# A two-layer hybrid trunk on one core: a room of its own for the third weight split, squares added on VectorE, an earlier first tile, and a new order in the long convolution and the attention

**Profiler page.** The page is one execution under the profiler, slowest core; times in us unless marked ns, Lnnn a source line. Parts: engine busy times, 40 slices in busy tenths (PEclk is TensorE's granted clock), DMA queues, the critical chain, the costliest instruction groups (busy, mean ns, idle before and its releaser), DMA issues.

```text
span 3252.6 us, 54706 instructions
## 1 busy us (share of the span) xinstructions
PE 3020.7 (93%) x20800; PEld 2824.1 (87%) x20800; DVE 1388.2 (43%) x2240; ACT 781.2 (24%) x1607; POOL 1442.5 (44%) x1106
## 2 busy tenths in 40 slices
...
DMA packets 79697, 287.12 MB, mean 88 GB/s; under 512 B 8322, under 2 KB 8324, under 8 KB 77572
## 3 DMA queue, kind: packets, MB, share of 16 engines
...
q10 hardware_dynamic: 1588, 9.10, 0.8%
...
HBM read 253.35 MB, written 30.93 MB: 87 GB/s over the span
## 4 chain that ended last, share of the span: by engine, by line
PE 76%; DVE 10%; POOLq 4%; issue 3%; DVEq 2%; ACT 1%; POOL 1%; DMA 1%; ACTq 0%; SPq 0%
PE ps_G L751 36%; PE ps_GPM L751 23%; POOLq L2403 2%; DVE outs L1914 2%; PE ps_GPM L849 2%; DVE outs L2037 2%; PE ps_M L878 1%; POOLq L2468 1%; DVE outs L2014 1%; PE ps_M L1142 1%; PE ps_M L1167 1%; PE ps_M L1017 1%; PE ps_M L1240 1%; POOLq L2401 1%; PE ps_M L1033 1%
## 5 line engine op out<-in xcount | busy, mean ns | idle before, releaser
L2400 POOL CAST w_hi<-ring 128x1024 fp32r<-128x1024 f32 x304 | 322.3, 1060 | 1565.3 <-PE ps_G L751 702.6
L2402 POOL TENSOR_TENSOR w_lo<-ring,w_hi 128x1024 fp32r<-128x1024 f32 x304 | 755.0, 2484 | 45.4 <-issue 1.0
L751 PE MATMUL ps_G<-x_hi,w_hi 128*128 128x320 f32 x1728 | 559.4, 324 | 27.4 <-POOLq L2403 12.4
L751 PE MATMUL ps_G<-x_hi,w_lo 128*128 128x320 f32 x1728 | 538.9, 312 | 0.0
L751 PE MATMUL ps_G<-h_lo,w_hi 128*128 128x320 f32 x1600 | 499.8, 312 | 0.0
L751 PEld LDWEIGHTS ps_G<-x_hi,w_hi 128*128 128x128 f32 x1728 | 330.3, 191 | 40.0 <-issue 21.5
L751 PE MATMUL ps_G<-room_o,w_hi 128*128 128x320 f32 x1248 | 328.1, 313 | 12.6 <-DVE room_o L1867 6.7
L751 PEld LDWEIGHTS ps_G<-x_hi,w_lo 128*128 128x128 f32 x1728 | 329.4, 191 | 0.0
L751 PE MATMUL ps_GPM<-room_o,w_hi 128*128 128x320 f32 x1248 | 324.9, 311 | 0.0
L751 PEld LDWEIGHTS ps_G<-h_lo,w_hi 128*128 128x128 f32 x1600 | 306.4, 191 | 1.9 <-issue 1.9
L751 PE MATMUL ps_G<-room_a,w_hi 128*128 128x320 f32 x960 | 223.6, 322 | 36.7 <-POOLq L2403 36.7
...
## 6 DMA issues: line engine op xcount, KB each, us to landing
...
```

Source lines behind the costliest of these rows:

```text
L751: m = pe.matmul(ap, w[wi][:, k, n0:n0 + width], acts[ai][k][:, a:b], start=(k == 0 and i == 0), stop=(k == chunks - 1 and i == 2))
L2400: nc.gpsimd.tensor_copy(hi, raw)
L2402: nc.gpsimd.tensor_tensor(wlo[:, slot * UNIT:(slot + 1) * UNIT], raw, hi.bitcast(F32), ALU.subtract)
```

**Old kernel.**

- median of 3 runs: 3254.38 us
- the profiled execution: 3254.38 us
- its span in the trace: 3252.6 us (1.8 us lie around it)
- PE busy: 3020.7 us, 93%
- POOL, DVE, ACT busy: 1442.5, 1388.2, 781.2 us
- mean granted clock of PE: 0.971 of full speed
- read from and written to HBM: 253.35 MB, 30.93 MB; 87 GB/s over the span
- the chain that ended last: PE 76%, DVE 10%, POOL's queue 4%

**Task.**

```python
for l in range(2):
    sh1, sc1, g1, sh2, sc2, g2 = split(cond @ w_mod + b_mod, 6)      # per channel, from the conditioning
    h = rmsnorm(x, norm1_g) * (1 + sc1) + sh1
    p = h @ w_in                                                     # all projections of three mixers
    o_a = gated_deltanet(...)              # 4 heads, chunks of 64
    o_b = differential_attention(...)      # 4 heads, two softmax maps: a = p[0] - lam * p[1]; o = a @ v
    o_c = hyena(...)                       # gv = v * x1; y = irfft(rfft(gv) * rfft(filter)); (y + gv * d) * x0
    x = x + g1 * ((sig(g_a) * (o_a @ w_br_a) + sig(g_b) * (o_b @ w_br_b) + sig(g_c) * (o_c @ w_br_c)) @ w_out)
    gate, up = split(rmsnorm(x, norm2_g) * (1 + sc2) + sh2 @ w_ffn_in)
    x = x + g2 * ((silu(gate) * up) @ w_ffn_out)
y = rmsnorm(x, final_g)                    # rmsnorm(x, g) = x / sqrt(mean(x * x) + 1e-6) * g
```

**Change tried.** In the order of the program: (a) the start is reordered, on PE and on SP; tile 0 is begun on chunks 0 to 3 after two of the four groups. (b) Unit 2 of the first step of A, `out`, f1_0, f2_0, f2_1 and f2_2 has a third room for `w_hi`, so that its split doesn't wait for a used unit; the second step of f2 makes its tiles one by one. (c) DVE adds the squares of chunks 1 to 6 to those of chunk 0, and PE sums two chunks, once, at the end (10 matmuls, 20 passes). (d) x is saved in three pieces. (e) In attention DVE combines a block before it takes the next maxima, and PE's projection pieces are cut around the turns. (f) In the long convolution the order of the spectra, of the inverse transform and of DVE's folds changes.

```diff
+FILTER_FIRST, FILTER_LAST = (0, 1, 2, 6, 7), (3, 4, 5)
+SIGNAL_ORDER = (0, 3, 1, 4, 2, 5, 6, 7)
...
+        third = rounded("w_hi_third", "sc", 2304, UNIT)
...
+        pieces = [(0, 4), (4, 6), (6, KC)]
+        x_saved = [sig_(f"x_saved_{first}", 16) for first, _ in pieces]
...
             for i in range(FIRST_MOD // 4):
                 sp.dma_start(first_units[i], MODS[i]).then_inc(first_in[i], 16)
                 if i == 1:
-                    sp.dma_start(par[:, :], PARAMS[0]).then_inc(par_in.sem, 16)
-            sp.sem_inc(unit_used, RAW)
-            for s in range(RAW):
-                sp.sem_inc(landed[s], 16)
-                sp.dma_start(rv[:, s, :], W[RAW + s]).then_inc(landed[s], 16)
+                    first_unit(0)
+                    first_unit(1)
+            first_unit(2)
+            sp.dma_start(par[:, :], PARAMS[0]).then_inc(par_in.sem, 16)
+            first_unit(3)
...
-                    for half in range(2):
-                        sp.wait_ge(layer_done.sem, layer_done.at(L - 1, 4 * half + 4))
-                        sp.dma_start(XS[:, 4 * half:4 * half + 4, :], xv[:, 4 * half:4 * half + 4, :]
-                                     ).then_inc(x_saved.sem, 16)
+                    for saved, (a, b) in zip(x_saved, pieces):
+                        sp.wait_ge(layer_done.sem, layer_done.at(L - 1, b))
+                        sp.dma_start(XS[:, a:b, :], xv[:, a:b, :]).then_inc(saved.sem, 16)
...
+                    one_product(phase, t, layer, step, acts, chunks, room=third if ready is not None and t == 2 else None)
...
-            def sum_squares(phase, layer, ks):
-                ap, fl, fr, n = turn(phase, "ss", layer)
-                for k in ks:
-                    if k == 0:
-                        pe.wait_ge(fr, n)
-                    pe.wait_ge(sq_ready.sem, sq_ready.at(layer, (0 if phase == "norm1" else KC) + k + 1))
+            def sum_squares(phase, layer):
+                ap, fl = fill(phase, "ss", layer)
+                pe.wait_ge(sq_added.sem, sq_added.at(layer, 1 if phase == "norm1" else 2))
+                for k in (0, KC - 1):
+                    if k:
+                        pe.wait_ge(sq_ready.sem, sq_ready.at(layer, (KC if phase == "norm1" else 2 * KC)))
                     for c in range(NCH):
                         m = pe.matmul(ap[:, c:c + 1], hv[:, k, c * P:(c + 1) * P], ones[:, 0:1],
                                       start=(k == 0 and c == 0), stop=(k == KC - 1 and c == NCH - 1))
-                    if k == KC - 1:
-                        m.then_inc(fl, 1)
+                m.then_inc(fl, 1)
...
+            def first_products():
+                chains = []
+                def tile_over(t, ks):
+                    w, tile, fl_a, fl_b = chains[t]
+                    for k in ks:
+                        pe.wait_ge(h_split.sem, h_split.at(0, k + 1))
+                        by_parts(tile[:, 0:HALF], w, 0, h_m, 0, HALF, KC, fl_a, ks=(k,))
+                        m = by_parts(tile[:, HALF:NT], w, 0, h_m, HALF, NT, KC, fl_b, ks=(k,))
+                    return m
+                for t in range(2):
+                    w = parts("A", t, 0, 0)
+                    _, fl_b = fill("A", f"t{t}_b", 0, 0)
+                    _, fl_a = fill("A", f"t{t}_a", 0, 0)
+                    chains.append((w, over_banks[t], fl_a, fl_b))
+                    tile_over(t, range(4))
+                    if t == 0:
+                        first_group(2)
+                        first_group(3)
+                for k in range(4, KC):
+                    for t in range(2):
+                        m = tile_over(t, (k,))
+                        if k == KC - 1:
+                            m.then_inc(unit_used, 1)
+                one_product("A", 2, 0, 0, h_m, room=third)
+                one_product("A", 3, 0, 0, h_m)
+            first_group(0)
+            sum_squares("norm1", 0)
+            first_group(1)
+            rms_spread("norm1", 0)
...
-                    job("attn", 3, "a", L, hd)
+                    job("attn", 3, "a", L, hd, range(0, 4))
                     transposed(3)
+                    job("attn", 3, "a", L, hd, range(4, KC))
...
+                    job("attn", 3, "b", L, hd, range(0, 3))
                     pe.wait_ge(at_copied.sem, at_copied.at(Q, 9))
                     ap, fl = f("o_p")
                     pe.matmul(ap[:, 0:P], vall[:, 5, :], aTp, start=True, stop=True).then_inc(fl, 1)
-                    job("attn", 3, "b", L, hd)
+                    job("attn", 3, "b", L, hd, range(3, KC))
...
+                spectra("hysin", "H", folded, 0, FILTER_LAST)
                 pe.wait_ge(gvtok.sem, gvtok.at(L, 4))
-                spectra("hydft", "X", tok, 4)
+                spectra("hydft", "X", tok, 4, SIGNAL_ORDER)
                 pe.wait_ge(inv_in.sem, inv_in.at(L, 16))
-                for j in range(4):
-                    ap, fl = fill("hydft", f"y_s{j}", L)
-                    for i in range(6):
-                        if j == 0 and i < 3:
+                for pairs in ((0, 1), (2,)):
+                    for j in range(4):
+                        name = f"y_s{j}"
+                        ap, fl = fill("hydft", name, L) if pairs[0] == 0 else turn("hydft", name, L)[0:2]
+                        for i in pairs:
                             pe.wait_ge(xprod.sem, xprod.at(L, i + 1))
-                        odd = i // 3
-                        m = pe.matmul(ap[:, odd * HALF_S:(odd + 1) * HALF_S], Ys[:, i, j * P:(j + 1) * P],
-                                      inv[:, i * HALF_S:(i + 1) * HALF_S], start=(i % 3 == 0), stop=(i % 3 == 2))
-                    m.then_inc(fl, 1)
+                            for odd in range(2):
+                                m = pe.matmul(ap[:, odd * HALF_S:(odd + 1) * HALF_S], Ys[:, 3 * odd + i, j * P:(j + 1) * P],
+                                              inv[:, (3 * odd + i) * HALF_S:(3 * odd + i + 1) * HALF_S],
+                                              start=(i == 0 and odd == 0), stop=(i == 2 and odd == 1))
+                        if pairs[0] == 2:
+                            m.then_inc(fl, 1)
...
+                    def residual_tiles(i):
+                        if i == 0:
+                            late_product(f"f2_{g}", L, i, n, L * (FT // 2) + ((first + n) // 2))
+                        for t in range(2 * (1 - i), 4):
+                            one_product(f"f2_{g}", t, L, i, act_f, n, room=third if (i, t) == (0, 2) else None)
+                    for i in range(2):
+                        residual_tiles(i)
+                sum_squares("norm1", L + 1)
...
+                    if k0 == 0:
+                        for saved, (a, _) in zip(x_saved, pieces):
+                            if k == a:
+                                act.wait_ge(saved.sem, saved.at(layer, 16))
...
-                        job("attn", (1, 1, 2, 2, 3)[qb], "ababa"[qb], L, hd)
-                        if 1 <= qb <= 4:
+                        if qb < 4:
+                            job("attn", (1, 1, 2, 2)[qb], "abab"[qb], L, hd)
+                        if qb:
                             turned(qb - 1)
+                    job("attn", 3, "a", L, hd)
...
+            def add_square(phase, layer, k):
+                if 0 < k < KC - 1:
+                    dve.wait_ge(sq_ready.sem, sq_ready.at(layer, (0 if phase == "norm1" else KC) + k + 1))
+                    tt(hv[:, 0, :], hv[:, 0, :], hv[:, k, :], ALU.add)
+                    dve.drain()
+                    if k == KC - 2:
+                        dve.sem_inc(sq_added.sem, 1)
...
+                        if k == 4 and late is not None:
+                            low(k - 1)
+                            late[0]()
                         for q, (a, b) in enumerate(((0, NS), (NS, NT))):
                             m = stt(hv[:, k, a:b], xv[:, k, a:b], gainv[:, i, k, q:q + 1], rstd[:, a:b], ALU.mult, ALU.mult)
                         m.then_inc(hnorm.sem, 1)
                         if k == 4 and late is not None:
-                            late()
-                        if k:
+                            late[1]()
+                        elif k:
                             low(k - 1)
...
                     for qb in range(1, 5):
+                        combine(qb - 1)
                         maxima(qb)
-                        combine(qb - 1)
...
+                dve.wait_ge(spec_ready.sem, spec_ready.at(L, 8))
...
+                            add_square(*norm, 4 * step + t)
...
-                    pool.wait_ge(unit_used, step * len(kinds) + (base - 1 if used is None else at + used))
+                    if room is None:
+                        pool.wait_ge(unit_used, step * len(kinds) + (base - 1 if used is None else at + used))
                     pool.sem_inc(passed, 1)
-                    hi = whi[:, to * UNIT:(to + 1) * UNIT]
```

(9 more changed lines are left out.)

186 lines of the change are left out of this document (95 added, 91 removed).

**After the run.** The edit saved 4.1% of the run time.

| | before | after |
|---|---|---|
| median | 3255.61 us | 3121.27 us (3117.89 to 3126.93, 4 runs) |
| ratio after to before | | 0.9588, 95% interval 0.9571 to 0.9606 |
| the profiled execution | 3254.38 us | 3122.87 us |
| its span | 3252.6 us | 3121.1 us |
| mean granted clock of PE | 0.971 | 0.983 |

The forecast was 3132 us, with a range of 3100 to 3180; the kernel is 4.1% faster. The two profiled executions are 131.5 us apart. The first part of the page of the changed kernel answers to the earlier trace rows: busy time, share of the span and instructions.

A forecast was written before the change was run, and what follows sets the result against it. PE, busy 93% of the span, was taken as the bound, with waits and low-clock stretches to remove. Terms 15 + 55 + 16 + 2 + 27 + 7 = 122 from 3254.4 give 3132 us; range 3100 to 3180.

The forecast's parts named there:

- The start: Start: shorter sum of squares, groups 2 and 3 moved, earlier weights bring tile 2 to about 57; −15 us (9 to 21).
- The third room: Weight products: a room for unit 2's split removes PE's waits for POOL and slow tiles behind; −55 us (41 to 58).
- 14.6 us of slow tiles: Within the third room's gain: tiles of out, f1_0, f2_0, f2_1 and f2_2 lose this behind the waits.
- The squares: Out and last f2: DVE's additions save PE 1.12 us per tile, 16 tiles; −16 us (11 to 18).
- The save: Ahead of layer 1's first tile: a shorter last transfer of x cuts PE's 6.4 us wait; −2 us (0 to 4).
- Attention: Attention: earlier combination and cut projection pieces remove waits of 28.7 us and slow stretches of 10; −27 us (18 to 37).
- The long convolution: Long convolution: earlier folds and gv, reordered spectra, y in two passes, 3.5 us per layer; −7 us (2 to 14).
- R1: Rival: waits go, but the clock does not come back and slow stretches are lost elsewhere; 3157 us; chance 0.17.
- R4: Rival: unit 3, split two rooms later, makes PE wait in unit 2's place; 3187 us; chance 0.06.
- R2: Rival: in attention DVE is the limit, its combination meeting POOL's split; 6 of 27 us remain; 3153 us; chance 0.13.
- R3: Rival: in attention combinations delay maxima, exponentials and scores, 4.3 us at each of 32; 3295 us; chance 0.03.
- signs of being wrong: Forecast wrong if PE's idle time falls by less than 70 us or moves to a wait not among the rows.

The follow-up runs named there:

- e5: The changed kernel, but PE makes modulation groups 2 and 3 ahead of tile 0 instead of behind its first four chunks; 3119.5 us.
- e1: The changed kernel, but unit 2 of each first step goes back to one of the two rooms and waits for a used unit; 3160.8 us.
- e2: The changed kernel, but in out and the last f2 PE sums every chunk's squares itself and DVE adds none there; 3141.5 us.
- e6: The changed kernel, but x is saved in two transfers of four chunks again; 3114.5 us in one run.
- e13: The changed kernel with both attention edits undone, the combination's place and the cut projection pieces; 3149.8 us.
- e3: The changed kernel, but in attention DVE takes a block's maxima first and combines the block before behind them; cut pieces stay; 3137.3 us.
- e8: The changed kernel, but DVE again waits for the filter's norm ahead of the folds and gv in the long convolution; 3134.4 us.
- e11: The changed kernel with the rooms of out's first step shifted by one, unit 1 taking the third room; 3129.1 us.

**Why the prediction was right, point by point.**

- **The start (−15).** Tile 2 came at 61.58 in the profiled execution, 58.4 to 60.7 in eight others and 55 in two, against 57. The groups' place, one of the three parts that it named, was worth nothing (e5).
- **The third room (−55).** 39.5 by e1, and 9 us of waits in the second steps of f2_0 and f2_1. The choice near the upper end was right for the idle time, for the reason given. The 14.6 us of slow tiles were put down to these waits, and that holds only in part: with the waits back, the tiles of out and f2_2, 10 of the 14.6, stay fast (e1), and two of f2_2's four had no wait ahead of them. Missed: the wait was to fall under 12 us and is 15.1; besides out's two there are three of 2.0 to 2.4 in Z and C, which the kernel before has too and the prediction didn't set aside.
- **The squares (−16, 11 to 18).** e2 gives 20. The cover on DVE held, though an addition took 2.54 us and not 0.89. The 5 us for 20 passes at the start's clock don't follow from its rows (14.76 × 20/80 = 3.7); they are not in the sum.
- **The save (−2).** 2.65 measured, but by another step: the prediction put it to the length of the last transfer, and e6 shows that it is the waiting piece by piece.
- **Attention (−27).** The two stretches lost 19.2 and 8.8, and e13 gives back 17.5 and 4.5; the shifted piece adds 1.3 to each of the four. The turns' 17.9 us of waits went, as forecast, in both layers. But the step that makes of them a gain, "Moving it forward gives the turn of block qb−1 those 2 us", failed for layer 1: there the scores pay what the turns gain (e3). The 10 us of slow stretches were not the waits': in e13 the waits are back and the clock is 1.00.
- **The long convolution (−7).** The gap of 3.8 per layer went (e8). The rest, the reordering, gave nothing: PE's waits behind the first spectrum were 1.63 + 2.08 + 2.96 = 6.7 us in the kernel before and are 1.27 + 1.22 + 6.15 = 8.6. From the first spectrum to out's first tile it takes 145.5 and 145.3 us, before 144.6 in both layers. What was late next was DVE's chain, which the prediction named but did not price.
- **The rivals.** R1 is refuted as a whole, by the clock, 0.971 to 0.983; its doubt that the slow stretches hang on the waits was right in out, f2_2 and the attention. R4 is refuted: no wait ahead of a unit 3. R2 did not take layer 0's gain, but its cause, the meeting with the split, is in layer 1's attention and in e11. R3's price was 1.9 us at one block per head of layer 1, not 4.3 at each.
- **Its signs of being wrong.** Both that the prediction names came. PE's idle time fell by 65.6 us, less than 70, and 12.3 us of it moved to DVE's merge, which is not among the rows. The time came out since busy time fell by 65.9. Some 28 of these are sums that PE no longer makes (16 × 1.12, and 14.76 to 4.31 us at the start); the other 38 fit the clock's 41 at most, not all of which is explained.
- **Not foreseen, and luck.** The DeltaNet stretches, which the change does not touch, took 2.0 and 3.3 us less. They are the same instructions; the clock fell once more in each of them before (0.68 from 188.24 to 193.57, against 1.00 at the same tile after), which was not tried. With the start some 4 us short and the squares some 4 over, that the sum lies this near is in part chance.
